# GpSimd takes the weight sums of two of the six seven-product quads in each FFN step

## The chip, the cores and the metric

The kernel runs on one core of a Trainium2 chip. The metric is device time in microseconds of that core, as the median of several runs. The engines that matter are TensorE (PE in the profile), VectorE (DVE), ScalarE (ACT) and GpSimd (POOL); weights come from HBM through DMAs that the SyncE queue (SP) issues. All data is fp32.

## The reference, cut to what matters

One decoder layer on 256 tokens of width 2048: three token mixers (differential attention, retention, attention into memory tokens), an output projection with residual, and then the part that the change touches, a SwiGLU FFN of width 5632:

```python
hf = _rms_norm(x, ffn_norm_g[l])
x = x + (jax.nn.silu(hf @ w_ffn_gate[l]) * (hf @ w_ffn_up[l])) @ w_ffn_down[l]
```

## The kernel before

It is a hand-written program with one instruction stream for each engine; the order of work is the order in the source, and engines wait for each other by semaphores that count up.

A product of fp32 matrices is made of three matmuls (`product`, L1497): each operand is split into a high part (ScalarE copies it to fp32r, `f_hi`) and a rest (VectorE subtracts the high part from the original, in place, `f_raw_rest`, `sum_rest`), and high x high, high x rest and rest x high are added up. The weights are split as they arrive, so each of their elements passes through ScalarE and VectorE once.

The FFN has 11 column blocks of 512. The first (`G_F0`) is made as the mixers' products are; then come ten **steps** (`feed_forward(f)`, f = 1 to 10), and the last block's down projection ends the kernel. A step makes gate and up of block f and the down projection of block f - 1. Its weights come in 12 **units** of 128 x 2048 elements (`quad`, L341) into five buffers; units 0 to 7 hold two row blocks of gate and two of up, units 8 to 11 a quarter of the down weights. TensorE goes through 18 **parts** in this order: N0, S0W, S0T, S1W, S1T, S2W, S2T, N1, S3W, S3T, S4W, S4T, S5W, S5T, D0, D1, D2, D3. N0 and N1 use their unit plainly (8 products of three matmuls), and so do D0 to D3. The other six units are **seven-product quads**: a 2 x 2 block of products is made from seven products in place of eight. Three of the seven use weights as they are (parts SiW, 9 matmuls), four use sums of weight blocks (parts SiT, 12 matmuls).

The sums of quad i are made by VectorE in `sum_first` (L1173: two sums, 1024 elements per partition in one instruction) and `sum_rest` (L1187: two more, 512 each, each built on the one before), into one of three sum buffers. A buffer is free when TensorE has used the sums of the quad three earlier. `sum_done` counts finished quads. The rest of the unit is written over the unit itself, so `low_three` (L1160), which does that for part SiW, waits until the sums of its quad are made; `high_sums` (L713) on ScalarE copies the sums to their high part, and `low_sums` (L1167) subtracts for part SiT. TensorE waits for each part's subtraction in `split_ready` (L1494). After S5T VectorE adds up the products (`products_out`, L1193), and waits there for TensorE.

The GpSimd queue holds small power functions in the mixers and, in the FFN, one adding DMA for each quarter of the down result (L414 to L417), which waits for ScalarE's copy of it out of PSUM (`down_copy`, L718). `down_copy` of D1, D2 and D3 of a step stands in the next step of ScalarE's queue.

Of the kernel before, what the change touches and what calls it, by code (L numbers as in the profile page):

```python
# [29 lines left out]
ALU = mybir.AluOpType  # L30
# [3 lines left out]
P = 128  # L34
# [3 lines left out]
NCOL = 512  # L38
# [9 lines left out]
NF = D_FF // NCOL  # L48
# [9 lines left out]
G_KV, G_MQ, G_PROJ, G_MB, G_DB, G_RB, G_OUT, G_F0, G_F = 0, 32, 48, 144, 192, 240, 288, 320, 336  # L58
# [3 lines left out]
KPAIR = (6, 0, 1, 2, 7, 3, 4, 5)  # L62
UNIT_PART = (0, 1, 3, 5, 7, 8, 10, 12, 14, 15, 16, 17)
PARTS, UNITS, SLOTS, RAWS, SUMS, NS = 18, 12, 5, 5, 3, 6
ALIGN = 8
SUM_PART = (2, 4, 6, 9, 11, 13)
N0, S0W, S0T, S1W, S1T, S2W, S2T, N1, S3W, S3T, S4W, S4T, S5W, S5T, D0, D1, D2, D3 = range(PARTS)
# [15 lines left out]
def program(nc, x, mem, positions, w_in, da_q_norm_g, da_k_norm_g, da_lambda_q1, da_lambda_k1,  # L83
# [6 lines left out]
    with ExitStack() as ctx:  # L90
# [3 lines left out]
        def sem(name):  # L94
            return ctx.enter_context(nc.semaphore(name))
# [71 lines left out]
        f_raw = [tile[f"f_raw{n}"] for n in range(RAWS)]  # L167
        f_rest = [rest[f"f_raw{n}"] for n in range(RAWS)]
        sums = [tile[f"sum{n}"] for n in range(SUMS)]
# [32 lines left out]
        pair_used = sem("pair_used")  # L202
# [32 lines left out]
        f_loaded = [sem(f"f_loaded{n}") for n in range(RAWS)]  # L235
        part_hi, part_lo, part_done = sem("part_hi"), sem("part_lo"), sem("part_done")
        sum_a, sum_b, sum_done = sem("sum_a"), sem("sum_b"), sem("sum_done")
        cmb_f, cmb_split, cmb_f4 = sem("cmb_f"), sem("cmb_split"), sem("cmb_f4")
        p1_out, u2_made, u3_made, u_done = sem("p1_out"), sem("u2_made"), sem("u3_made"), sem("u_done")
        gate_sum, up_sum, silu_done, gated_up = sem("gate_sum"), sem("up_sum"), sem("silu_done"), sem("gated_up")  # L240
# [5 lines left out]
        def part(f, p):  # L246

            return (f - 1) * PARTS + p

        def slot(f, p):  # L250
            return part(f, p) % SLOTS

        def sum_buf(f, i):
            return ((f - 1) * NS + i) % SUMS

        def unit(f, u):

            return (f - 1) * UNITS + u
# [118 lines left out]
        @block.gpsimd  # L377
        def _(pool):
            nc.gpsimd.memset(ident[:], 0.0).then_inc(zeroed, 1)
            nc.gpsimd.memset(mask[:], 0.0).then_inc(zeroed, 1)  # L380
            nc.gpsimd.memset(minus_half[:], -0.5).then_inc(zeroed, 1)
            nc.gpsimd.iota(rel[:], pattern=[[1, 256]], base=0, channel_multiplier=-1,
                           allow_small_or_imprecise_dtypes=True).then_inc(zeroed, 1)
            pool.wait_ge(zeroed, 4)
            nc.gpsimd.affine_select(out=ident[:], in_=ident[:], compare_op=ALU.not_equal, fill=1.0, base=0,
                                    pattern=[[-1, P]], channel_multiplier=1).then_inc(masks, 1)
            nc.gpsimd.affine_select(out=mask[:], in_=mask[:], compare_op=ALU.is_ge, fill=NEG, base=0,
                                    pattern=[[-1, P]], channel_multiplier=1).then_inc(masks, 1)
            nc.gpsimd.affine_select(out=rel[:], in_=rel[:], compare_op=ALU.is_ge, fill=FAR, base=0,
                                    pattern=[[1, 256]], channel_multiplier=-1).then_inc(masks, 1)  # L390

            def row_roots(k):
                for t in range(TB):

                    pool.wait_ge(row_mean, 2 * k + t + 1 if k < 2 else 5)
                    nc.gpsimd.tensor_tensor(row_rstd[:, k, t:t + 1], row_ms[:, k, t:t + 1], minus_half[:, 0:1],
                                            ALU.pow).then_inc(row_root, 1)

            def head_roots(ready, done, i, n):
                pool.wait_ge(ready, i + 1)  # L400
                nc.gpsimd.tensor_tensor(rstd[:, 0:n], ms[:, 0:n], minus_half[:, 0:n], ALU.pow).then_inc(done, 1)

            row_roots(0)
            row_roots(1)
            with pool.Fori(0, MEM_H) as i:
                head_roots(M["mean"], M["root"], i, 4)
            with pool.Fori(0, 4) as i:
                head_roots(A["mean"], A["root"], i, 16)
                head_roots(A["omean"], A["oroot"], i, 4)
            with pool.Fori(0, 4) as i:  # L410
                head_roots(R["omean"], R["oroot"], i, 4)
            row_roots(2)

            for n in range(4 * (NF - 1)):  # L414
                pool.wait_ge(down_out, n + 1)
                pool.dma_start(proj[:, :, (n % 4) * NCOL:(n % 4 + 1) * NCOL], down[n % 2][:],
                               accum_op=ALU.add).then_inc(down_added[n % 2], 16)  # L417


        @block.scalar  # L420
        def _(act):
# [54 lines left out]
            for s in range(32):  # L476
# [8 lines left out]
                if s in (13, 15, 23, 31):  # L485
                    if s == 13:
                        act.wait_ge(row_root, 2)
                    n = (s - 6) // 8 if s == 13 else s // 8
# [27 lines left out]
            with act.Fori(0, MEM_H) as i:  # L516
                for s in range(16):
# [11 lines left out]
                    if s == 6:  # L529
                        act.wait_ge(M["negmax"], i + 1)  # L530
                        for t in range(TB):
                            e = act.activation(pm[:, t, 0:256], at[:, 2, t * 256:(t + 1) * 256], ACT.Exp,
                                               bias=nmx[:, 0, t:t + 1], scale=MEM_D ** -0.5,
                                               accum_out=den[:, 0, t:t + 1])
# [176 lines left out]
                act.activation(f_hi[slot(f, p)][:, 0:3], f_raw[unit(f, u) % RAWS][:, 1:4], ACT.Copy).then_inc(part_hi, 1)  # L711

            def high_sums(f, p, i):  # L713
                act.wait_ge(sum_done, (f - 1) * NS + i + 1)
                slot_free(f, p)
                act.activation(f_hi[slot(f, p)][:], sums[sum_buf(f, i)][:], ACT.Copy).then_inc(part_hi, 1)  # L716

# [57 lines left out]
        def _(v):  # L775
# [318 lines left out]
            for s in range(32):  # L1094
# [4 lines left out]
                if s % 8 == 7:  # L1099
                    n = s // 8  # L1100
# [57 lines left out]
                                ALU.subtract).then_inc(part_lo, 1)  # L1158

            def low_three(f, p, u, i):  # L1160
                v.wait_ge(sum_done, (f - 1) * NS + i + 1)
                v.wait_ge(part_hi, part(f, p) + 1)
                r = unit(f, u) % RAWS
                v.tensor_tensor(f_rest[r][:, 1:4], f_raw[r][:, 1:4], f_hi[slot(f, p)][:, 0:3].bitcast(F32),  # L1164
                                ALU.subtract).then_inc(part_lo, 1)
# [7 lines left out]
            def sum_first(f, i, u):  # L1173

                r, t = f_raw[unit(f, u) % RAWS], sums[sum_buf(f, i)]
                if f == 1 and i == 0:
                    v.wait_ge(cmb_split, 4)
                if (f - 1) * NS + i >= SUMS:
                    e, j = divmod((f - 1) * NS + i - SUMS, NS)
                    v.wait_ge(part_done, part(e + 1, SUM_PART[j]) + 1)  # L1180
                elif i == 2:
                    v.wait_ge(pair_used, G_F0 + 16)
                v.wait_ge(f_loaded[unit(f, u) % RAWS], 32 * (unit(f, u) // RAWS + 1))
                v.tensor_tensor(t[:, 0:2], r[:, 1:4:2], r[:, 0:1].to_broadcast([P, 2, NCOL]),  # L1184
                                ALU.add).then_inc(sum_a, 1)

            def sum_rest(f, i, u):  # L1187
                r, t, n = f_raw[unit(f, u) % RAWS], sums[sum_buf(f, i)], (f - 1) * NS + i + 1
                v.wait_ge(sum_a, n)
                step(v.tensor_tensor(t[:, 2], t[:, 0], r[:, 3], ALU.add), sum_b, n)  # L1190
                v.tensor_tensor(t[:, 3], t[:, 2], r[:, 2], ALU.add).then_inc(sum_done, 1)  # L1191
# [21 lines left out]

            def feed_forward(f):
                sum_first(f, 0, 1)
                low_whole(f, N0, 0)
                sum_rest(f, 0, 1)
                sum_first(f, 1, 2)
                low_three(f, S0W, 1, 0)
                if f == 1:  # L1220
                    activations(G_F0 + 15, U_F0)
                    low_sums(f, S0T, 0)
                    low_acts(f, aT_lo, aT_hi, at[:, 0:2, :])
                    sum_rest(f, 1, 2)
                else:
                    low_sums(f, S0T, 0)
                    sum_rest(f, 1, 2)
                    low_acts(f, aT_lo, aT_hi, at[:, 0:2, :])
                sum_first(f, 2, 3)
                low_three(f, S1W, 2, 1)  # L1230
                low_sums(f, S1T, 1)
                sum_rest(f, 2, 3)
                low_three(f, S2W, 3, 2)
                low_sums(f, S2T, 2)
                sum_first(f, 3, 5)
                low_whole(f, N1, 4)
                sum_rest(f, 3, 5)
                sum_first(f, 4, 6)
                low_three(f, S3W, 5, 3)
                low_sums(f, S3T, 3)  # L1240
                sum_rest(f, 4, 6)
                sum_first(f, 5, 7)
                low_three(f, S4W, 6, 4)
                low_sums(f, S4T, 4)
                sum_rest(f, 5, 7)
                low_three(f, S5W, 7, 5)
                low_sums(f, S5T, 5)
                low_whole(f, D0, 8)
                products_out(f)
                low_whole(f, D1, 9)  # L1250
                low_whole(f, D2, 10)
                gate_and_up(f)
                low_whole(f, D3, 11)
                multiply(f)
# [400 lines left out]
```

## Time and profile before

| | us |
|---|---|
| median of 3 runs | 1638.16 (1637.96 to 1638.16) |
| the profiled execution | 1638.1 |
| its span, first to last instruction | 1636.3 |

| engine | busy us | share of the span |
|---|---|---|
| TensorE, matmuls | 1628.2 | 100% |
| VectorE | 1183.0 | 72% |
| ScalarE | 884.2 | 54% |
| GpSimd | 79.7 | 5% |

Matmuls are pipelined: the profile gives each a duration of about 0.39 us, while they start some 0.23 us apart. TensorE's pace is therefore read from the start of one to the start of the next. The granted TensorE clock is 1.0 over the whole span. The FFN steps lie between 986 and 1605 us.

### The profile page before, as it was taken

The numbers are of one execution on the slowest core, as the hardware profiler recorded it, in microseconds if no ns is written. First come the engines' busy times: TensorE is split into PE (matmuls) and PEld (weight loads), VectorE is DVE, ScalarE is ACT, GpSimd is POOL, SyncE is SP. The second block draws the span as 40 slices with busy tenths as digits, with TensorE's granted clock in tenths as the row PEclk, the third lists the DMA queues.
The fourth block names the chain that finished last, engine by engine and source line by source line (L and its number), as shares of the span: only waits on it lengthen the run. The fifth ranks groups of instructions, "written<-read, shape, count | busy, mean of one in ns | idle before, by whom it ended". The sixth has DMA issues, their size and how long they took to land.

```text
span 1636.3 us, 20500 instructions
## 1 busy us (share of the span) xinstructions
PE 1628.2 (100%) x7412; PEld 1345.8 (82%) x7412; DVE 1183.0 (72%) x1201; ACT 884.2 (54%) x964; POOL 79.7 (5%) x73
## 2 busy tenths in 40 slices
PE   9999999999999999999999999999999999999999
PEld 7888888888888888888888887888888888888887
DVE  5565544554577767655565579999999999999995
ACT  6654544444555554444444564665665666656653
POOL 0000000000011100000000000100100100100101
PEclk9999999999999999999999999999999999999999
DMA  9876556566555555576655566868868868868866
GB/s 335 282 208 193 172 161 181 170 194 191 174 168 166 158 177 167 182 234 193 194 179 186 183 223 203 243 208 252 248 211 249 246 218 243 245 218 246 251 211 177
DMA packets 178002, 341.30 MB, mean 209 GB/s; under 512 B 11792, under 2 KB 16400, under 8 KB 177168
## 3 DMA queue, kind: packets, MB, share of 16 engines
q1 hardware_dynamic: 167056, 319.45, 60.4%
q0 software_dynamic: 10880, 20.97, 7.0%
q8 instruction: 41, 0.67, 0.2%
q14 instruction: 25, 0.20, 0.0%
HBM read 317.31 MB, written 2.10 MB: 195 GB/s over the span
## 4 chain that ended last, share of the span: by engine, by line
PE 97%; DVE 2%; DMA 0%; ACT 0%; issue 0%; SPq 0%; DVEq 0%
PE acc L1284 56%; PE at L1499 8%; PE at L1500 8%; PE at L1501 8%; PE acc L1500 4%; PE acc L1501 4%; PE acc L1499 4%; PE at L1306 2%; DVE sum_rest L1170 1%; PE at L1359 0%; PE at L1344 0%; DMA raw<-in_w_mem_kv 0%; DVE f_raw_rest L1164 0%; DVE sum L1184 0%; ACT f_hi L716 0%
## 5 line engine op out<-in xcount | busy, mean ns | idle before, releaser
L784 DVE TENSOR_TENSOR w_lo<-raw,w_hi 128x1024 fp32r<-128x1024 f32 x332 | 402.8, 1224 | 344.5 <-ACT w_hi L428 342.5
L428 ACT ACTIVATE w_hi<-raw 128x1024 fp32r<-128x1024 f32 x332 | 351.4, 1061 | 424.2 <-PE acc L1284 402.4
L1284 PE MATMUL acc<-w_hi,hT_hi 128*128 128x512 f32 x896 | 354.1, 395 | 0.1
L1284 PE MATMUL acc<-w_hi,hT_lo 128*128 128x512 f32 x896 | 349.1, 390 | 0.0
L1284 PE MATMUL acc<-w_lo,hT_hi 128*128 128x512 f32 x896 | 348.9, 389 | 0.0
L1284 PEld LDWEIGHTS acc<-w_hi,hT_hi 128*128 128x128 f32 x896 | 168.3, 188 | 36.4 <-issue 1.3
L1284 PEld LDWEIGHTS acc<-w_hi,hT_lo 128*128 128x128 f32 x896 | 168.2, 188 | 35.5
L1284 PEld LDWEIGHTS acc<-w_lo,hT_hi 128*128 128x128 f32 x896 | 168.4, 188 | 33.9
L716 ACT ACTIVATE f_hi<-sum 128x2048 fp32r<-128x2048 f32 x60 | 115.3, 1922 | 124.1 <-DVE sum L1191 124.1
L1284 PE MATMUL acc<-w_hi,oT_hi 128*128 128x512 f32 x448 | 176.1, 393 | 1.8 <-DVE oT_lo L803 1.3
L1284 PE MATMUL acc<-w_hi,oT_lo 128*128 128x512 f32 x448 | 174.5, 390 | 0.0
L1284 PE MATMUL acc<-w_lo,oT_hi 128*128 128x512 f32 x448 | 174.4, 389 | 0.0
L1157 DVE TENSOR_TENSOR f_raw_rest<-f_raw,f_hi 128x2048 fp32r<-128x2048 f32 x64 | 145.2, 2283 | 3.7 <-ACT f_hi L706 3.7
L1170 DVE TENSOR_TENSOR sum_rest<-sum,f_hi 128x2048 fp32r<-128x2048 f32 x60 | 137.2, 2287 | 3.9 <-ACT f_hi L716 3.9
L1499 PE MATMUL at<-f_hi,aT_hi 128*128 128x512 f32 x320 | 124.7, 390 | 0.0
L1501 PE MATMUL at<-f_hi,aT_lo 128*128 128x512 f32 x320 | 124.6, 389 | 0.0
L1500 PE MATMUL at<-f_raw_rest,aT_hi 128*128 128x512 f32 x320 | 124.6, 389 | 0.0
L706 ACT ACTIVATE f_hi<-f_raw 128x2048 fp32r<-128x2048 f32 x64 | 119.8, 1904 | 0.3 <-DMA f_raw<-in_w_ffn_up 0.3
L1499 PE MATMUL acc<-f_hi,hT_hi 128*128 128x512 f32 x280 | 110.0, 393 | 0.3 <-DVE f_raw_rest L1157 0.3
L1501 PE MATMUL acc<-f_hi,hT_lo 128*128 128x512 f32 x280 | 109.0, 389 | 0.0
L1164 DVE TENSOR_TENSOR f_raw_rest<-f_raw,f_hi 128x1536 fp32r<-128x1536 f32 x60 | 105.2, 1754 | 0.7
L1284 PEld LDWEIGHTS acc<-w_hi,oT_hi 128*128 128x128 f32 x448 | 84.1, 188 | 19.4 <-issue 1.5
(215 smaller groups left out, 2207.1 us busy)
## 6 DMA issues: line engine op xcount, KB each, us to landing
raw<-in_w_in SPq DMA_DIRECT2D x208, 512.0 KB, 4.1
f_raw<-in_w_ffn_down SPq DMA_DIRECT2D x88, 512.0 KB, 4.7
f_raw<-in_w_ffn_gate SPq DMA_DIRECT2D x80, 512.0 KB, 4.0
f_raw<-in_w_ffn_up SPq DMA_DIRECT2D x80, 512.0 KB, 5.1
proj<-down POOLq DMA_DIRECT2D x40, 512.0 KB, 6.3
raw<-in_w_mem_kv SPq DMA_DIRECT2D x32, 512.0 KB, 6.5
raw<-in_w_out SPq DMA_DIRECT2D x32, 512.0 KB, 3.6
raw<-in_w_o_mem SPq DMA_DIRECT2D x16, 512.0 KB, 4.7
```

Of the source, the lines that this page charges most:

```text
L428: act.activation(w_hi[:, s % RING], raw[:, s % RING], ACT.Copy).then_inc(hi_done, 1)
L706: act.activation(f_hi[slot(f, p)][:], f_raw[unit(f, u) % RAWS][:], ACT.Copy).then_inc(part_hi, 1)
L716: act.activation(f_hi[slot(f, p)][:], sums[sum_buf(f, i)][:], ACT.Copy).then_inc(part_hi, 1)
L784: v.tensor_tensor(w_lo[:, s % RING], raw[:, s % RING], w_hi[:, s % RING].bitcast(F32), ALU.subtract).then_inc(lo_done, 1)
L1157: v.tensor_tensor(f_rest[r][:], f_raw[r][:], f_hi[slot(f, p)][:].bitcast(F32), ALU.subtract).then_inc(part_lo, 1)
L1164: v.tensor_tensor(f_rest[r][:, 1:4], f_raw[r][:, 1:4], f_hi[slot(f, p)][:, 0:3].bitcast(F32), ALU.subtract).then_inc(part_lo, 1)
L1170: v.tensor_tensor(sums_rest[n][:], sums[n][:], f_hi[slot(f, p)][:].bitcast(F32), ALU.subtract).then_inc(part_lo, 1)
L1284: e = pe.matmul(acc[p][:, t, :], a[:, k0 + k, tok], w[:, s % RING, k, :], start=first and k == 0 and n == 0, stop=last and k == 1 and n == 2)
L1306: return pe.transpose(out, src, ident[:])
L1499: pe.matmul(dst, hi, whi, start=first, stop=False)
L1500: pe.matmul(dst, hi, wlo, start=False, stop=False)
L1501: return pe.matmul(dst, lo, whi, start=False, stop=last)
```

## The change

Quads 2 and 5 of each step (`POOL_QUADS`) get their sums from GpSimd, by the same three additions into the same buffers. GpSimd's queue now runs through the steps: the adding DMAs of D1 to D3 of the step before, the sums of quads 2 and 5, the adding DMA of D0. Three new semaphores count GpSimd's sums, VectorE's own count runs over four quads a step, and `low_three` and `high_sums` wait for the count of whichever engine made the quad's sums. VectorE's `sum_first` and `sum_rest` of quads 2 and 5 are gone.

```diff
+POOL_QUADS = (2, 5)
+VECTOR_QUADS = (0, 1, 3, 4)
...
-            for n in range(4 * (NF - 1)):
+            def add_down(n):
                 pool.wait_ge(down_out, n + 1)
                 pool.dma_start(proj[:, :, (n % 4) * NCOL:(n % 4 + 1) * NCOL], down[n % 2][:],
                                accum_op=ALU.add).then_inc(down_added[n % 2], 16)
+
+            def quad_sums(f, i, u):
+                r, t, n = f_raw[unit(f, u) % RAWS], sums[sum_buf(f, i)], pool_count(f, i)
+                if (f - 1) * NS + i >= SUMS:
+                    e, j = divmod((f - 1) * NS + i - SUMS, NS)
+                    pool.wait_ge(part_done, part(e + 1, SUM_PART[j]) + 1)
+                else:
+                    pool.wait_ge(pair_used, G_F0 + 16)
+                pool.wait_ge(f_loaded[unit(f, u) % RAWS], 32 * (unit(f, u) // RAWS + 1))
+                nc.gpsimd.tensor_tensor(t[:, 0:2], r[:, 1:4:2], r[:, 0:1].to_broadcast([P, 2, NCOL]),
+                                        ALU.add).then_inc(pool_a, 1)
+                pool.wait_ge(pool_a, n)
+                nc.gpsimd.tensor_tensor(t[:, 2], t[:, 0], r[:, 3], ALU.add).then_inc(pool_b, 1)
+                pool.wait_ge(pool_b, n)
+                nc.gpsimd.tensor_tensor(t[:, 3], t[:, 2], r[:, 2], ALU.add).then_inc(pool_sums, 1)
+
+            for f in range(1, NF):
+                if f > 1:
+                    for n in range(1, 4):
+                        add_down(4 * (f - 2) + n)
+                quad_sums(f, 2, 3)
+                quad_sums(f, 5, 7)
+                add_down(4 * (f - 1))
+            for n in range(1, 4):
+                add_down(4 * (NF - 2) + n)
...
             def high_sums(f, p, i):
-                act.wait_ge(sum_done, (f - 1) * NS + i + 1)
+                if i in POOL_QUADS:
+                    act.wait_ge(pool_sums, pool_count(f, i))
+                else:
+                    act.wait_ge(sum_done, vector_count(f, i))
...
             def low_three(f, p, u, i):
-                v.wait_ge(sum_done, (f - 1) * NS + i + 1)
+                if i in POOL_QUADS:
+                    v.wait_ge(pool_sums, pool_count(f, i))
+                else:
+                    v.wait_ge(sum_done, vector_count(f, i))
...
-                sum_first(f, 2, 3)
                 low_three(f, S1W, 2, 1)
                 low_sums(f, S1T, 1)
-                sum_rest(f, 2, 3)
                 low_three(f, S2W, 3, 2)
...
-                sum_first(f, 5, 7)
                 low_three(f, S4W, 6, 4)
                 low_sums(f, S4T, 4)
-                sum_rest(f, 5, 7)
                 low_three(f, S5W, 7, 5)
```

## Rows read from the trace of the kernel before

**Rows 1.** The page: busy time of each engine, and the chain that ended last.

```profile
PE 1628.2 (100%) x7412; PEld 1345.8 (82%) x7412; DVE 1183.0 (72%) x1201; ACT 884.2 (54%) x964; POOL 79.7 (5%) x73
...
PE 97%; DVE 2%; DMA 0%; ACT 0%; issue 0%; SPq 0%; DVEq 0%
```

**Rows 2.** Windows of one step: busy by engine, PEclk, DMA share, GB/s.

```profile
1116.00:1178.00 62.00, 62.00 (x279) 51.34 (x278) 58.54 (x45) 38.19 (x31) 4.75 (x4) 1.00 0.79 237
...
1488.00:1550.00 62.00, 62.00 (x279) 51.34 (x278) 58.61 (x44) 38.15 (x31) 5.04 (x5) 1.00 0.79 237
```

**Rows 3.** The chain in order of time: start us, us, what.

```profile
712.38 108.84 PE acc L1284 x480
...
1050.73 0.87 PE at L1306 x8
...
1547.83 0.87 PE at L1306 x8
```

**Rows 4.** Timeline of TensorE, first two steps: start us, us, engine, line, operation.

```profile
986.21 0.39 PE L1499 MATMUL acc<-f_hi,hT_hi 128*128 128x512 f32 x1
...
1050.56 0.71 PE L1306 MATMUL at<-ident,proj 128*128 128x128 f32 x5
...
1112.73 1.03 PE L1306 MATMUL at<-ident,proj 128*128 128x128 f32 x8
```

**Rows 5.** Groups of VectorE by form, one step: busy us, mean ns.

```profile
L1184 DVE TENSOR_TENSOR sum<-f_raw 128x1024 f32<-128x1024 f32 x6 | 7.3, 1218 | 0.0
L1191 DVE TENSOR_TENSOR sum<-sum,f_raw 128x512 f32<-128x512 f32 x6 | 4.2, 692 | 0.2
L1190 DVE TENSOR_TENSOR sum<-sum,f_raw 128x512 f32<-128x512 f32 x6 | 4.1, 683 | 0.0
```

**Rows 6.** Waits of VectorE, second step to end: total us, times, longest.

```profile
DVE proj L1197 <- PE acc L1501: 22.9, 9, 2.6
```

**Rows 7.** Timeline of GpSimd: the last adding DMA ahead of the third step's sums.

```profile
1114.50 1.20 POOL L416 DMA_DIRECT2D proj<-down  x1 [4.26 <-ACT down L724]
```

**Rows 8.** Timeline of VectorE, third step: quad 2, S2W, S5T, products out.

```profile
1116.29 1.21 DVE L1184 TENSOR_TENSOR sum<-f_raw 128x1024 f32<-128x1024 f32 x1
...
1122.74 1.76 DVE L1164 TENSOR_TENSOR f_raw_rest<-f_raw,f_hi 128x1536 fp32r<-128x1536 f32 x1
...
1146.31 2.29 DVE L1170 TENSOR_TENSOR sum_rest<-sum,f_hi 128x2048 fp32r<-128x2048 f32 x1 [0.20 <-ACT f_hi L716]
...
1153.33 0.69 DVE L1197 TENSOR_TENSOR proj<-at,proj 128x512 f32<-128x512 f32 x1 [2.53 <-PE acc L1501]
```

**Rows 9.** Timeline of TensorE, third step: first matmuls of S2W, N1 and S5T.

```profile
1128.58 0.39 PE L1499 MATMUL at<-f_hi,hT_hi 128*128 128x512 f32 x1
...
1133.34 0.39 PE L1499 MATMUL acc<-f_hi,hT_hi 128*128 128x512 f32 x1
...
1150.34 0.39 PE L1499 MATMUL at<-f_hi,cmb_hi 128*128 128x512 f32 x1
```

**Rows 10.** Groups of GpSimd by form: busy us, mean ns.

```profile
L389 POOL TENSOR_SCALAR_AFFINE_SELECT rel<-rel 128x256 f32<-128x256 f32 x1 | 0.4, 404 | 0.0
...
L387 POOL TENSOR_SCALAR_AFFINE_SELECT mask<-mask 128x128 f32<-128x128 f32 x1 | 0.3, 293 | 0.0
```

**Rows 11.** Timeline of GpSimd: powers of 16 and 4 elements.

```profile
342.68 2.90 POOL L401 TENSOR_TENSOR rstd<-ms,minus_half 128x16 f32<-128x16 f32 x1 [51.66 <-DVE ms L810]
451.65 1.01 POOL L401 TENSOR_TENSOR rstd<-ms,minus_half 128x4 f32<-128x4 f32 x1 [106.06 <-DVE ms L810]
456.37 3.95 POOL L401 TENSOR_TENSOR rstd<-ms,minus_half 128x16 f32<-128x16 f32 x1 [3.71 <-DVE ms L810]
```

**Rows 12.** Timeline of GpSimd: an instruction that waits for GpSimd's own last one.

```profile
1.69 0.29 POOL L385 TENSOR_SCALAR_AFFINE_SELECT ident<-ident 128x128 f32<-128x128 f32 x1 [0.16 <-POOL rel L382]
```

**Rows 13.** Timeline of VectorE beside two of those powers.

```profile
342.76 1.22 DVE L784 TENSOR_TENSOR w_lo<-raw,w_hi 128x1024 fp32r<-128x1024 f32 x1 [0.16 <-ACT w_hi L428]
...
456.34 1.23 DVE L784 TENSOR_TENSOR w_lo<-raw,w_hi 128x1024 fp32r<-128x1024 f32 x1
```

More of the change, by code:

```diff
@@ L237, in program @@
         sum_a, sum_b, sum_done = sem("sum_a"), sem("sum_b"), sem("sum_done")
+        pool_a, pool_b, pool_sums = sem("pool_a"), sem("pool_b"), sem("pool_sums")
         cmb_f, cmb_split, cmb_f4 = sem("cmb_f"), sem("cmb_split"), sem("cmb_f4")
@@ L254, in sum_buf, with vector_count, pool_count @@
             return ((f - 1) * NS + i) % SUMS
+        def vector_count(f, i):
+            return (f - 1) * len(VECTOR_QUADS) + VECTOR_QUADS.index(i) + 1
+        def pool_count(f, i):
+            return (f - 1) * len(POOL_QUADS) + POOL_QUADS.index(i) + 1
         def unit(f, u):
@@ L1180, in sum_first @@
                     v.wait_ge(part_done, part(e + 1, SUM_PART[j]) + 1)
-                elif i == 2:
-                    v.wait_ge(pair_used, G_F0 + 16)
                 v.wait_ge(f_loaded[unit(f, u) % RAWS], 32 * (unit(f, u) // RAWS + 1))
@@ L1187, in sum_rest @@
             def sum_rest(f, i, u):
-                r, t, n = f_raw[unit(f, u) % RAWS], sums[sum_buf(f, i)], (f - 1) * NS + i + 1
+                r, t, n = f_raw[unit(f, u) % RAWS], sums[sum_buf(f, i)], vector_count(f, i)
                 v.wait_ge(sum_a, n)
```

## The prediction

> **What bounds the kernel now.** Read the page's busy line and chain first: TensorE is busy for the whole span, VectorE for 72% of it, and the chain that ended last is 97% TensorE and 2% VectorE [rows 1]. These are averages, and the change touches only the ten FFN steps, so the next view is the windows of single steps. In a 62 us window of a step TensorE is busy for 62.00 us and VectorE for 58.5 us [rows 2]: VectorE is nearly full, which makes relieving it look worth while, yet TensorE has no gap. Whether TensorE also runs at its own pace is read from the chain: outside the FFN, 480 matmuls follow each other in 108.84 us, 0.2268 us each, and one set of eight transposes takes 0.87 us. A step has 270 matmuls (24 in each of N0, N1 and D0 to D3, 9 in each weight part, 12 in each sum part) and eight transposes: 270 x 0.2268 + 0.87 = 62.1 us. The chain passes the transposes of the second and of the tenth step at 1050.73 and 1547.83, so a step lasts 497.1 / 8 = 62.14 us [rows 3]. From the second step on nothing but TensorE's own pace sets the time, and a faster VectorE can give nothing there.
>
> Only the first step is longer. It starts at 986.21 and ends where the second's transposes start, 1050.56: 64.35 us, against 1112.73 - 1050.56 = 62.17 us for the next [rows 4]. **The most that the change can win is thus 2.2 us**, 0.13%. A measurement of this kernel can tell about 0.2%, 3.3 us, from no change, so the question is only whether the change is harmless or costs something.
>
> **What is removed.** A quad's sums are three VectorE instructions: 1218 + 692 + 683 ns = 2.59 us [rows 5]. Two quads of six leave VectorE: 5.18 us a step, from a queue that has only about 3.6 us of idle time in 62.1, 2.5 of which are one wait for TensorE ahead of `products_out` (22.9 us in nine steps) [rows 2, 6]. That wait matters below: once in each step VectorE is brought back into step with TensorE, so what VectorE loses or wins in one step isn't carried into the next.
>
> **What is added, and what waits for it.** GpSimd makes the same three sums, in its own queue. Quad 2 stands behind the last `add_down` of the step before; that transfer's issue ends at 1114.50 + 1.20 = 1115.70, about when VectorE starts the same sums now, 1116.29 [rows 7, 8]. Quad 5 needs the buffer that quad 2 leaves when S2T ends, 1133.34 [rows 9]. Behind quad 5 stands one `add_down`, whose input comes after D0, at 1150.34 + 36 x 0.2268 = 1158.5 [rows 9]; the DMA's move past the sums costs nothing while quad 5 takes under 25 us. The waits for `pool_sums` are met in two queues: VectorE's `low_three` of S2W (at 1122.74 now [rows 8]) and of S5W, behind which all its later work is queued, and ScalarE's `high_sums`, behind which the next copies stand. TensorE reaches S2W at 1128.58 [rows 9]. So if GpSimd worked beside VectorE undisturbed, a quad 2 that started at 1115.70 could take 1128.58 - 1.76 - 1115.70 = 11.1 us before TensorE felt it, and quad 5, due at S5W (1150.34 - 9 x 0.2268 = 1148.30), 1148.30 - 1.76 - 1133.34 = 13.2 us.
>
> **What GpSimd's sums cost.** No row has a GpSimd addition of this size. Its nearest rows are the two affine selects that read one tensor: 404 ns for 256 elements per partition, 293 ns for 128. That is 0.87 ns per element and 0.18 us fixed [rows 10]. A quad has 1024 + 512 + 512 = 2048 elements in three instructions. At the pace of one stream it takes 3 x 0.18 + 2048 x 0.87 / 1000 = 2.3 us; if the two inputs are read one after the other, 3 x 0.18 + 2048 x 1.73 / 1000 = 4.1 us; if the output takes its turn too, 5.9 us. The far bound is the power function, (2.90 - 1.01) / 12 = 0.157 us for each element of a row [rows 11], 320 us a quad; I leave it out of the sum, as an addition is nearer to a select (one pass over the elements) than to a power. I take 4.1 us, because the sum has two input tensors where the select has one, and keep 2.3 and 5.9 for the range. Between its own dependent instructions GpSimd sat idle for 0.16 us [rows 12]; two such gaps add 0.32 us.
>
> **Whether it lies beside VectorE's work.** This decides the case, and the trace has one hint. Three of the four 16-wide powers start 0.03 us after a VectorE subtraction of two SBUF tensors (456.37 after 456.34, which ends at 457.57) and take 3.95 to 3.96 us; the fourth starts 0.08 us ahead of such a subtraction (342.68, 342.76) and takes 2.90 us [rows 11, 13]. The difference, 1.05 us, is most of what was left of the subtraction. So GpSimd stood still while VectorE read two SBUF tensors. That the reverse holds isn't shown: that power read only 16 elements per input, and the subtraction behind it took the usual 1.22 us. The Trainium skill says so in "SBUF — State Buffer", section "Who interferes with whom": a VectorE instruction with two SBUF inputs contends with a GpSimd instruction that reads SBUF, and the one that comes second is blocked until the first ends. The trace agrees in the one direction it has, with its 1.05 us.
>
> Almost all of VectorE's FFN work is of that kind, subtractions of one SBUF tensor from another. If the two engines exclude each other, a quad's 4.1 us are lost to VectorE in any order of turns: either GpSimd runs and VectorE stands, or VectorE goes first and stands later, at the `low_three` that waits for `pool_sums`. I then count the quad at 4.1 + 0.32 = 4.42 us, and VectorE falls behind by 4.42 - 2.59 = 1.83 us per quad, 3.66 us a step.
>
> **How much of that TensorE feels.** VectorE finishes the subtraction for S5T at 1146.31 + 2.29 = 1148.60; TensorE starts S5T at 1150.34 [rows 8, 9]. That lead, 1.74 us, is the cover of this edit, and since VectorE is brought into step once a step it is there afresh each time. What is over it holds TensorE up: 3.66 - 1.74 = 1.92 us a step. In the first step there is less lead, but less work around quad 2 as well; I count it like the others. Ten steps give 19.2 us. The profiled execution takes 1638.1 us, 1.8 more than its span, and stands at the median of the runs, 1638.16. **Forecast: 1638.1 + 19.2 = 1657.3 us.** With the two ends for a quad: 2.3 us gives a lag of 0.1 us a step, all covered, 1638 us; 5.9 us gives 2 x (6.2 - 2.59) - 1.74 = 5.5 us a step, 1693 us.
>
> The Trainium skill has a price in "GPSIMD Engine Reference", section "3.1 Elementwise — side-by-side cycle accounting": 4497 ns for an addition of 2048 fp32 elements on GpSimd, as against 2293 ns on VectorE. By that figure in place of 4.1 us a quad would be some 4.8 us with the gaps, the loss 2.7 us a step and the time an estimated 1665 us.
>
> **The rivals.**
> *Not slower: GpSimd doesn't hold VectorE up.* For it: the subtraction behind the 2.90 us power kept its 1.22 us [rows 13]. Against it: the 1.05 us. Then a quad has 11 us of room and needs about 4.4; nothing is late, and the first step may give back up to 2.2 us: 1635.9 to 1638.5 us, most likely 1637.
> *Blocked, but short.* The lag stays under the lead while a quad takes less than 2.59 + 1.74 / 2 = 3.46 us with its gaps. The one-stream pace (2.6 us) would do it. Time 1638 us, within 0.2%. Against it: two inputs.
> *Late sums.* Without any blocking the sums are simply slow, over 11 us a quad; VectorE and ScalarE wait for `pool_sums`. At 15 us it costs 3.9 us for quad 2 and 1.8 for quad 5 in each step, 1638 + 57 = 1695 us. Only the power rows speak for such a pace.
> *The change does nothing at all* can't be: VectorE's instructions are gone from its queue; that their going is worth nothing is the first rival.
>
> **How the numbers follow.** Forecast, 0.69: the likeliest one's own range is 1642 to 1690. No hold-up, 0.22. Blocked but short, 0.05. Late sums, 0.04. Faster by over 0.2% would need more than the 2.2 us there is to win: 0.01, as a remainder of the first rival. Within 0.2%: 0.26 from the first two rivals. Slower: 0.73. The range reaches down to the first rival, 1636, as it holds more than 2 in 10, and up to 1680, where a quad costs GpSimd some 5.2 us; above that I leave out the last part of the forecast's range and the late sums, about 0.1.
>
> **What would show it.** Right: GpSimd's sums at 1.1 us for 512 and 2.0 us for 1024 elements, or more; VectorE subtractions stretched, or with idle time released by GpSimd, around them; TensorE waiting in S4W to S5T of each step for a VectorE subtraction; steps of about 64 us in place of 62.14; the wait ahead of `products_out` shrunk from 2.5 us. Wrong: VectorE's subtractions at 1.76 and 2.29 us beside running GpSimd sums, TensorE with no gap, and VectorE merely idle for 5 us more in a step. Also wrong, if the time rises: TensorE's wait at S2W or S5W ending on GpSimd with unstretched VectorE instructions ahead of it.

## The result, and the profile after

The changed kernel takes 1666.2 us (median; 1665.57 to 1666.61) against 1638.16 us: ratio 1.0169, 95% interval 1.0152 to 1.0187. It is slower by 28 us, 9 us more than the forecast's 19.2. The profiled execution's span is 1663.8 us, 27.5 more than before.

The page of the changed kernel, busy line and chain, to be read beside [rows 1]:

```profile
PE 1636.8 (98%) x7412; PEld 1343.9 (81%) x7412; DVE 1204.5 (72%) x1141; ACT 883.1 (53%) x964; POOL 251.3 (15%) x133
...
PE 74%; DVE 12%; POOL 5%; issue 4%; ACT 3%; DMA 1%; SPq 0%; DVEq 0%; POOLq 0%; ACTq 0%
```

VectorE has 60 instructions fewer and is busy 21.5 us longer. TensorE's share of the chain has fallen from 97% to 74%; VectorE has 12%, and GpSimd, ScalarE and issue time have most of the rest. Nothing of this says yet who held up whom. One step of the changed kernel in the window view (columns as in [rows 2]):

```profile
1184.00:1249.00 65.00, 63.09 (x280) 51.25 (x279) 60.88 (x40) 38.26 (x31) 22.03 (x10) 1.00 0.76 227
```

TensorE is now idle for 1.9 us in 65. The timeline of GpSimd in that step, the fourth (from the last adding DMA ahead of the sums to the next one):

```profile
1184.29 1.20 POOL L425 DMA_DIRECT2D proj<-down  x1 [4.26 <-ACT down L761]
1185.04 2.89 POOL L436 TENSOR_TENSOR sum<-f_raw 128x1024 f32<-128x1024 f32 x1
1188.01 2.71 POOL L439 TENSOR_TENSOR sum<-sum,f_raw 128x512 f32<-128x512 f32 x1
1190.80 3.22 POOL L441 TENSOR_TENSOR sum<-sum,f_raw 128x512 f32<-128x512 f32 x1
1203.37 2.99 POOL L436 TENSOR_TENSOR sum<-f_raw 128x1024 f32<-128x1024 f32 x1 [9.36 <-PE acc L1535]
1206.44 2.69 POOL L439 TENSOR_TENSOR sum<-sum,f_raw 128x512 f32<-128x512 f32 x1
1209.21 3.21 POOL L441 TENSOR_TENSOR sum<-sum,f_raw 128x512 f32<-128x512 f32 x1
...
1249.20 1.20 POOL L425 DMA_DIRECT2D proj<-down  x1 [4.27 <-ACT down L761]
```

The two DMAs are one step apart: 64.91 us, against 62.14 before [rows 3], a loss of 2.77 us, and nine steps are like this one. The first step, by TensorE's timeline of its first matmul and the next step's transposes,

```profile
985.99 0.39 PE L1533 MATMUL acc<-f_hi,hT_hi 128*128 128x512 f32 x1
...
1052.70 1.03 PE L1340 MATMUL at<-ident,proj 128*128 128x128 f32 x8
```

takes 66.71 us where it took 64.35 [rows 4]. Together they lose 9 x 2.77 + 2.36 = 27.3 us, nearly all of the span's 27.5. VectorE's timeline of the same step (subtractions usually take 1.75 us for 1536 elements and 2.28 for 2048, a sum of 512 takes 0.68):

```profile
1186.38 3.17 DVE L1204 TENSOR_TENSOR f_raw_rest<-f_raw,f_hi 128x1536 fp32r<-128x1536 f32 x1 [0.22 <-ACT f_hi L745]
1189.48 3.39 DVE L1210 TENSOR_TENSOR sum_rest<-sum,f_hi 128x2048 fp32r<-128x2048 f32 x1
1194.05 1.76 DVE L1204 TENSOR_TENSOR f_raw_rest<-f_raw,f_hi 128x1536 fp32r<-128x1536 f32 x1 [1.18 <-POOL sum L441]
...
1204.01 3.97 DVE L1204 TENSOR_TENSOR f_raw_rest<-f_raw,f_hi 128x1536 fp32r<-128x1536 f32 x1
1207.90 3.38 DVE L1210 TENSOR_TENSOR sum_rest<-sum,f_hi 128x2048 fp32r<-128x2048 f32 x1
1211.20 1.77 DVE L1228 TENSOR_TENSOR sum<-sum,f_raw 128x512 f32<-128x512 f32 x1
...
1213.74 1.76 DVE L1204 TENSOR_TENSOR f_raw_rest<-f_raw,f_hi 128x1536 fp32r<-128x1536 f32 x1
1215.68 2.29 DVE L1210 TENSOR_TENSOR sum_rest<-sum,f_hi 128x2048 fp32r<-128x2048 f32 x1 [0.19 <-ACT f_hi L753]
...
1219.56 2.28 DVE L1210 TENSOR_TENSOR sum_rest<-sum,f_hi 128x2048 fp32r<-128x2048 f32 x1
...
1225.92 0.69 DVE L1235 TENSOR_TENSOR proj<-at,proj 128x512 f32<-128x512 f32 x1 [1.87 <-PE acc L1535]
```

Laid side by side, the two timelines read as turns. GpSimd's second sum starts at 1188.01 and stands until VectorE's 3.17 us subtraction ends at 1189.55; it then runs and ends at 1190.72. VectorE's next subtraction is issued at 1189.48, stands for 1.1 us, to within 0.13 us of that end, and runs its usual 2.28 us, to 1192.87. GpSimd's third sum, issued at 1190.80, stands until 1192.87 and ends at 1194.02; VectorE's `low_three` waits for it (1.18 us, released by GpSimd) and starts at 1194.05. What the instructions are over their usual time, with that wait, is what VectorE loses: 1.42 + 1.11 + 1.18 = 3.71 us to quad 2 and 2.22 + 1.10 + 1.09 = 4.41 us to quad 5, 8.1 us a step for 5.18 us saved. TensorE, same step, where it starts late:

```profile
1211.33 0.50 PE L1533 MATMUL at<-f_hi,cmb_hi 128*128 128x512 f32 x1 [0.57 <-DVE sum_rest L1210]
...
1215.55 0.50 PE L1533 MATMUL at<-f_hi,hT_hi 128*128 128x512 f32 x1 [1.19 <-DVE f_raw_rest L1204]
...
1218.03 0.50 PE L1533 MATMUL at<-f_hi,cmb_hi 128*128 128x512 f32 x1
...
1222.92 0.39 PE L1533 MATMUL at<-f_hi,cmb_hi 128*128 128x512 f32 x1
```

These are the first matmuls of S3T, S4W, S4T and S5T. From the start of one part to the start of the next, TensorE is 0.72, 1.5 and 0.4 us late against its usual pace in the first three, each time until VectorE's subtraction has ended; it doesn't wait in S5W or S5T.

### The profile page after: what moved, and what is told of

Read it like the earlier page. It is cut to its first block, busy times and chain, and to the rows that moved or that the text cites. A ratio compares the mean times of both kernels' runs of the same rounds, so it can differ in the third digit from the quotient of the medians.

```text
span 1663.8 us, 20500 instructions
## 1 busy us (share of the span) xinstructions
PE 1636.8 (98%) x7412; PEld 1343.9 (81%) x7412; DVE 1204.5 (72%) x1141; ACT 883.1 (53%) x964; POOL 251.3 (15%) x133
## 4 chain that ended last, share of the span: by engine, by line
PE 74%; DVE 12%; POOL 5%; issue 4%; ACT 3%; DMA 1%; SPq 0%; DVEq 0%; POOLq 0%; ACTq 0%
PE acc L1318 53%; PE at L1533 5%; PE at L1535 5%; PE at L1534 5%; DVE sum_rest L1210 4%; DVE f_raw_rest L1204 2%; ACT f_hi L753 2%; DVE sum L1222 2%; POOL sum L441 2%; PE at L1340 1%; DVE f_raw_rest L1194 1%; DVE sum L1228 1%; POOL sum L439 1%; POOL sum L436 1%; POOL proj L425 1%
## 5 line engine op out<-in xcount | busy, mean ns | idle before, releaser
L1210 DVE TENSOR_TENSOR sum_rest<-sum,f_hi 128x2048 fp32r<-128x2048 f32 x60 | 159.1, 2652 | 3.8 <-ACT f_hi L753 3.8
L1204 DVE TENSOR_TENSOR f_raw_rest<-f_raw,f_hi 128x1536 fp32r<-128x1536 f32 x60 | 139.5, 2325 | 13.0 <-POOL sum L441 10.6
L410 POOL TENSOR_TENSOR rstd<-ms,minus_half 128x4 f32<-128x4 f32 (+1 forms) x16 | 26.9, 1682 | 612.9 <-DVE ms L847 612.9
```

The source lines that it names most:

```text
L1210: v.tensor_tensor(sums_rest[n][:], sums[n][:], f_hi[slot(f, p)][:].bitcast(F32), ALU.subtract).then_inc(part_lo, 1)
```

## The experiments

Two theories. **Exclusion**: a GpSimd addition and a VectorE instruction with two SBUF inputs can't run at the same time, so GpSimd's sums cost VectorE their own duration wherever they meet. **Late sums**: GpSimd is merely slow (9 us from issue to end of a quad), and what costs is the wait for `pool_sums`.

**Quad 2 alone.**

```diff
-POOL_QUADS = (2, 5)
-VECTOR_QUADS = (0, 1, 3, 4)
+POOL_QUADS = (2,)
+VECTOR_QUADS = (0, 1, 3, 4, 5)
...
-                quad_sums(f, 5, 7)
...
+                sum_first(f, 5, 7)
                 low_three(f, S4W, 6, 4)
                 low_sums(f, S4T, 4)
+                sum_rest(f, 5, 7)
```

> GpSimd makes quad 2's sums only; VectorE keeps quad 5's. Theory of exclusion (a GpSimd addition and a VectorE subtraction of two SBUF tensors can't run together; in the changed kernel quad 2 stretched VectorE's instructions by 1.42 + 1.10 us and made it wait 1.18 us, 3.70 us, against 2.59 us saved): VectorE falls 1.1 us behind per step, every lead from S2T on is at least 1.74 us, TensorE doesn't wait: 1638 us, give or take 1.5 for the first step. Theory of late sums (GpSimd's quad takes 9 us whatever VectorE does, and what costs is the wait for pool_sums, 1.18 us per step and all of it at quad 2): the loss stays with this half, about 1.2 us a step or more, 1650 us or above.

Measured: 1638.24 us, ratio 1.0001 (0.9991 to 1.0010). From its VectorE timeline, S2W and `products_out` of one step:

```profile
1122.61 1.76 DVE L1203 TENSOR_TENSOR f_raw_rest<-f_raw,f_hi 128x1536 fp32r<-128x1536 f32 x1 [1.18 <-POOL sum L441]
...
1151.74 0.69 DVE L1234 TENSOR_TENSOR proj<-at,proj 128x512 f32<-128x512 f32 x1 [1.07 <-PE acc L1536]
```

The wait for GpSimd's sum is there, 1.18 us as in the changed kernel, and the time is that of before. TensorE's matmuls wait for no other engine in the steps; the wait ahead of `products_out` has shrunk from 2.53 [rows 8] to 1.07 us, so VectorE ends S5T and D0 some 1.5 us later, inside its lead. So the wait for `pool_sums` isn't what costs.

**Quad 5 alone.** The same edit the other way: `POOL_QUADS = (5,)`, and VectorE makes quad 2's sums where it did before.

> GpSimd makes quad 5's sums only; VectorE keeps quad 2's. Exclusion, with the lag counted where it peaks: quad 5's additions stretch VectorE by 4.4 us between S3W and S4T, where only the first of its three saved sums (1.13 us) has been saved yet; 3.3 us of lag at S4W against a lead of 2.75 us before: 0.5 to 1 us a step, 1643 to 1648 us. Exclusion with the lag counted at S5T alone, as the forecast did it: 4.4 - 2.59 = 1.8 us against a lead of 1.74 us, 1639 us. Late sums: nobody waited for quad 5's sums in the changed kernel, so 1638 us.

Measured: 1651.87 us, ratio 1.0081 (1.0065 to 1.0098). Half the change costs about half the loss, and it is the half whose sums nobody waited for. Its VectorE timeline, and TensorE's first matmuls of S4W and S4T:

```profile
1203.31 4.49 DVE L1209 TENSOR_TENSOR sum_rest<-sum,f_hi 128x2048 fp32r<-128x2048 f32 x1
1207.72 1.77 DVE L1229 TENSOR_TENSOR sum<-sum,f_raw 128x512 f32<-128x512 f32 x1
1209.53 1.67 DVE L1230 TENSOR_TENSOR sum<-sum,f_raw 128x512 f32<-128x512 f32 x1
```

```profile
1213.05 0.50 PE L1536 MATMUL at<-f_hi,hT_hi 128*128 128x512 f32 x1 [0.39 <-DVE f_raw_rest L1203]
1215.54 0.50 PE L1536 MATMUL at<-f_hi,cmb_hi 128*128 128x512 f32 x1
```

VectorE loses 2.21 + 1.09 + 0.98 = 4.3 us, and TensorE waits at S4W and S4T. The lag counted where it peaks had the mechanism. Its figure, 1643 to 1648, was too low: at S4T the lead is smaller still, a step takes 63.28 us (1.14 more than before), and the first step alone loses 3.3 us. Counting at S5T alone would have given 1639.

**Additions that nobody waits for.**

```diff
+            def other_work(f, i, u):
...
+                src = rel[:].unsqueeze(1).to_broadcast([P, 2, 256])
+                for k in range(4):
+                    if n > 1 or k > 0:
+                        pool.wait_ge(pool_sums, 4 * (n - 1) + k)
+                    nc.gpsimd.tensor_tensor(g_mem[:], src, src, ALU.add).then_inc(pool_sums, 1)
```

> The kernel before, with VectorE making all six quads' sums, and beside it GpSimd adding constants that no one uses (rel + rel into g_mem, both idle in the FFN): four additions of 512 elements at the place of quad 2's sums and four at quad 5's. No engine waits for them. Exclusion: each addition takes about 1.1 us from VectorE, 8.8 us a step with nothing saved; against the 1.74 us lead some 7 us a step, about 1708 us, with stretched VectorE subtractions. Late sums: nobody waits, 1638 us.

Measured: 1684.57 us, ratio 1.0283 (1.0262 to 1.0304). GpSimd's group and two of VectorE's stretched subtractions:

```profile
L432 POOL TENSOR_TENSOR g_mem<-rel 128x512 f32<-128x512 f32 x80 | 153.7, 1922 | 134.4 <-PE acc L1526 98.1 <-PE acc L1309 31.6
```

```profile
1193.42 2.59 DVE L1189 TENSOR_TENSOR f_raw_rest<-f_raw,f_hi 128x1536 fp32r<-128x1536 f32 x1
1195.94 3.12 DVE L1195 TENSOR_TENSOR sum_rest<-sum,f_hi 128x2048 fp32r<-128x2048 f32 x1
```

No data passes between the engines, and VectorE is stretched all the same: exclusion, shown by itself. The size was off. An addition that met one of these instructions took 0.84 us from VectorE, not 1.1, and the loss is 46 us and not 70. These additions read one small tensor twice where the sums read two; which difference makes them cheaper wasn't tried.

**Writes alone.** The same places, with eight memsets of 512 elements each.

```diff
-                    nc.gpsimd.tensor_tensor(g_mem[:], src, src, ALU.add).then_inc(pool_sums, 1)
+                    nc.gpsimd.memset(g_mem[:], 0.0).then_inc(pool_sums, 1)
```

> As the run with unrelated additions, but GpSimd only writes: sixteen memsets of 512 elements a step into the same idle tile, eight at each place, no input read. If only GpSimd's reads get in the way of VectorE's second SBUF input: 1638 us, no VectorE instruction stretched. If any GpSimd instruction that touches SBUF does, each microsecond of memset is lost to VectorE: at some 0.5 us each 8 us a step, about 1700 us.

Measured: 1638.27 us, ratio 1.0000 (0.9991 to 1.0010). GpSimd's group, and VectorE's subtractions in steps two to ten:

```profile
L431 POOL MEMSET g_mem<- 128x512 f32 x160 | 88.8, 555 | 174.7 <-PE acc L1525 135.1 <-PE acc L1308 31.6
```

```profile
L1194 DVE TENSOR_TENSOR sum_rest<-sum,f_hi 128x2048 fp32r<-128x2048 f32 x53 | 121.2, 2287 | 3.5 <-ACT f_hi L740 3.5
...
L1188 DVE TENSOR_TENSOR f_raw_rest<-f_raw,f_hi 128x1536 fp32r<-128x1536 f32 x53 | 92.9, 1753 | 0.6
```

8.9 us of writing in each step, and no subtraction is longer. The Trainium skill says in "SBUF — State Buffer", section "Who interferes with whom", that a VectorE instruction with two SBUF inputs contends with a GpSimd instruction that reads SBUF and not with one that only writes it. Both halves agree with these runs, +46 us and none.

**One input.** Eight copies at each place, in place of the four additions (`tensor_copy(g_mem[:], src)`).

> As the run with unrelated additions, with eight copies of 512 elements (one input read, one output) at each of the two places in place of four additions. Exclusion by reads: a copy reads 512 elements where an addition reads 1024, so it should take about half as much from VectorE, some 0.4 us each; sixteen of them about the 6 us a step that eight additions took, near 1680 us. If only additions with two inputs get in the way: 1638 us.

Measured, in one execution: 1680.22 us. VectorE's timeline:

```profile
1194.64 2.70 DVE L1196 TENSOR_TENSOR sum_rest<-sum,f_hi 128x2048 fp32r<-128x2048 f32 x1
1197.26 1.10 DVE L1216 TENSOR_TENSOR sum<-sum,f_raw 128x512 f32<-128x512 f32 x1
```

Its sums of 512 elements go from 0.68 to 1.10 us and its 2048 subtractions from 2.28 to 2.70: 0.42 us for a copy, half of an addition's 0.84. As the memsets took nothing, the charge goes by what GpSimd reads.

**Beside PSUM inputs.** Two of the unrelated additions a step, started when S5T ends.

```diff
+            def other_work(f):
...
+                pool.wait_ge(part_done, part(f, S5T) + 1)
+                for k in range(2):
...
+                    nc.gpsimd.tensor_tensor(g_mem[:], src, src, ALU.add).then_inc(pool_sums, 1)
```

> The kernel before with two unrelated additions of 512 elements a step, started when S5T ends, beside the four VectorE instructions of products_out, each of which reads one input from PSUM and one from SBUF. Exclusion only for two SBUF inputs: those four keep 0.68 to 0.69 us, the additions take their undisturbed time, and only the subtraction for D1 behind them may be stretched, by up to 0.8 us, against a lead of 0.3 us: 1638 to 1644 us. Exclusion for every VectorE instruction that reads SBUF: the four are stretched by about 1.7 us together and TensorE waits in D1: 1650 us or above.

Measured, in one execution: 1638.4 us. GpSimd's group, then GpSimd's and VectorE's timelines:

```profile
L426 POOL TENSOR_TENSOR g_mem<-rel 128x512 f32<-128x512 f32 x20 | 20.7, 1037 | 413.3 <-PE acc L1519 412.5
```

```profile
1091.55 2.15 POOL L426 TENSOR_TENSOR g_mem<-rel 128x512 f32<-128x512 f32 x2 [37.65 <-PE acc L1519]
```

```profile
1091.56 0.69 DVE L1215 TENSOR_TENSOR proj<-at,proj 128x512 f32<-128x512 f32 x1 [2.56 <-PE acc L1519]
1092.29 0.69 DVE L1216 TENSOR_TENSOR proj<-at,proj 128x512 f32<-128x512 f32 x1
1092.89 0.68 DVE L1217 TENSOR_TENSOR proj<-at,proj 128x512 f32<-128x512 f32 x1
```

The two additions take 2.15 us beside VectorE instructions that read PSUM and one SBUF tensor; these keep their 0.69 us, so neither engine stands. This is also the undisturbed price of an addition of 512 elements: 1.04 us on average over the twenty.

**The sums left out.**

```diff
-                nc.gpsimd.tensor_tensor(t[:, 0:2], r[:, 1:4:2], r[:, 0:1].to_broadcast([P, 2, NCOL]),
-                                        ALU.add).then_inc(pool_a, 1)
...
+                nc.gpsimd.memset(t[:], 0.0).then_inc(pool_sums, 1)
```

> The changed kernel with quads 2 and 5 given zeros for sums: one memset of 2048 elements by GpSimd stands where its three additions were, so the additions of these two quads are left out and VectorE is as free as the change was to make it. If relieving VectorE is worth only what the first step loses to it: 1636 to 1638 us. If VectorE's load cost TensorE anything in the other nine steps, lower, 1630 us or less. If GpSimd's writes or the handing over by semaphores cost: above 1640 us.

Measured: 1636.19 us, ratio 0.9986 (0.9977 to 0.9996), 2.1 us under the 1638.31 of the kernel before in the same comparison. A step's window:

```profile
1116.00:1178.00 62.00, 62.00 (x279) 51.30 (x279) 54.02 (x39) 38.66 (x31) 8.30 (x7) 1.00 0.79 238
```

VectorE has 4.5 us more idle time in the step [rows 2], and TensorE, full before, is full still. The gain lies in the first step, by TensorE's first matmul and the next step's transposes:

```profile
988.09 0.39 PE L1528 MATMUL acc<-f_hi,hT_hi 128*128 128x512 f32 x1
...
1050.29 1.04 PE L1335 MATMUL at<-ident,proj 128*128 128x128 f32 x8
```

That is 62.20 us where it was 64.35 [rows 4]. The adding DMAs stand where the change put them and the semaphores are handed over as in the change, so neither of these costs anything; nor did the DMAs' place cost anything beside the memsets.

**Quad 5 later.**

```diff
+                if i == 5:
+                    pool.wait_ge(part_done, part(f, N1) + 1)
                 pool.wait_ge(f_loaded[unit(f, u) % RAWS], 32 * (unit(f, u) // RAWS + 1))
```

> The changed kernel, with GpSimd's sums of quad 5 held back until TensorE has finished N1 (5.4 us after S2T). Exclusion with the lag counted where it peaks: the same microseconds are taken from VectorE, but later, behind the subtraction for S3T and partly behind that for S4W; the lag is then 1.1 - 1.13 + 2.2 = 2.2 us at S4W (lead 2.75), 3.3 at S4T (lead 2.6) and 2.9 at S5T (lead 1.74), so TensorE loses about 1.2 us a step in place of 2.77: 1650 to 1655 us. Exclusion with only the sum of the lag mattering: 1666 us as before. Late sums: sums made later can only cost more, 1666 us or above.

Measured: 1659.06 us, ratio 1.0122 (1.0105 to 1.0138). VectorE around quad 5, then TensorE at S4T:

```profile
1208.13 3.85 DVE L1206 TENSOR_TENSOR f_raw_rest<-f_raw,f_hi 128x1536 fp32r<-128x1536 f32 x1
1211.91 3.38 DVE L1212 TENSOR_TENSOR sum_rest<-sum,f_hi 128x2048 fp32r<-128x2048 f32 x1
...
1216.47 1.76 DVE L1206 TENSOR_TENSOR f_raw_rest<-f_raw,f_hi 128x1536 fp32r<-128x1536 f32 x1 [1.18 <-POOL sum L443]
```

```profile
1215.35 0.50 PE L1535 MATMUL at<-f_hi,cmb_hi 128*128 128x512 f32 x1 [0.95 <-DVE sum_rest L1212]
```

VectorE loses the same amount to quad 5 (2.10 + 1.10 + 1.18 = 4.4 us), some 5 us later, and waiting longer makes the kernel 7 us faster than the change. So the place of the loss decides, not its sum alone, and late sums are refuted once more. The gain fell short of the expectation, 1650 to 1655. VectorE was 1.5 us behind after quad 2, not 1.1: without its own sum ahead of S1W it waits 0.22 us there for ScalarE, whose copy ends when it always did, and small gaps make up the rest. At S5T, set beside the step before the change as in the table below, it is 3.5 us behind, not 2.9; over the lead of 1.74 that is 1.8 us, and S5T, not S4T, sets this step, which takes 64.08 us.

No version that makes all the sums is faster than the kernel before; 2.1 us is all that there is to win with the two quads' sums gone altogether.

## Why the prediction came out as it did

*What bounds the kernel, and the ceiling of 2.2 us*: held. Leaving the sums out gave 2.1 us, in the first step.

*The price of a sum*: the estimate from the select rows was 0.18 + 512 x 1.73 / 1000 = 1.07 us for 512 elements; undisturbed it is 1.04. For a quad 4.42 us were counted; VectorE lost 3.71 to quad 2 and 4.41 to quad 5.

*Exclusion in both directions*: held. The 1.05 us of [rows 11] was the same thing seen from GpSimd's side. The turns in the changed kernel's timelines show both, to within some 0.1 us. The Trainium skill states in "SBUF — State Buffer", section "Who interferes with whom", that the second one is blocked until the first ends; the turns agree with it.

*The lag at S5T*: forecast 3.66 us; measured 3.45 (below). That the two lie so close is partly luck. VectorE lost 8.1 us a step to the two quads where 8.8 were counted, but fell another 0.5 us behind by small waits and gaps that the forecast had at nothing, 0.22 of them the wait for ScalarE ahead of S1W.

*"That lead, 1.74 us, is the cover of this edit"*: this is the step that failed. The forecast set the net lag of the whole step against the lead at its last part. Quad 5's sums start as soon as S2T frees their buffer, and their cost falls on VectorE between S3W and the sums of quad 4, while `sum_rest` of quad 5, half of what the quad saves, was queued only after S4T. Between the two the lag exceeds that at the end by more than the lead does (at S4T by 1.74 us against 0.85). The instructions of the kernel before that are needed to see it, VectorE's subtractions for S3T, S4W and S4T, and TensorE's first matmuls of these parts:

```profile
1134.37 2.28 DVE L1170 TENSOR_TENSOR sum_rest<-sum,f_hi 128x2048 fp32r<-128x2048 f32 x1
...
1139.04 1.75 DVE L1164 TENSOR_TENSOR f_raw_rest<-f_raw,f_hi 128x1536 fp32r<-128x1536 f32 x1
1140.71 2.28 DVE L1170 TENSOR_TENSOR sum_rest<-sum,f_hi 128x2048 fp32r<-128x2048 f32 x1
...
1140.82 0.39 PE L1499 MATMUL at<-f_hi,cmb_hi 128*128 128x512 f32 x1
...
1143.54 0.39 PE L1499 MATMUL at<-f_hi,hT_hi 128*128 128x512 f32 x1
...
1145.58 0.39 PE L1499 MATMUL at<-f_hi,cmb_hi 128*128 128x512 f32 x1
```

The third step of before starts at 1112.73 [rows 4] and the fourth of the changed kernel at 1182.52, so 69.79 us are taken off the latter's times. Lead is TensorE's start less VectorE's end, before; lag is VectorE's end after, less 69.79, less its end before. The last column is lag less lead, by how much TensorE has to be late by then:

| part | lead before, us | lag after, us | lag less lead, us |
|---|---|---|---|
| S3T | 1140.82 - 1136.65 = 4.17 | 1141.49 - 1136.65 = 4.84 | 0.67 |
| S4W | 1143.54 - 1140.79 = 2.75 | 1145.71 - 1140.79 = 4.92 | 2.17 |
| S4T | 1145.58 - 1142.99 = 2.59 | 1148.18 - 1142.99 = 5.19 | 2.60 |
| S5T | 1150.34 - 1148.60 = 1.74 | 1152.05 - 1148.60 = 3.45 | 1.71 |

The largest entry, 2.60 us at S4T, sets the step; with the matmuls' slower restart after each wait it makes the 2.77 us measured. The last line is the one that the forecast took, 1.92 us forecast for 1.71. Ten steps of 1.92 us against 2.36 + 9 x 2.77 is the whole difference between 19.2 and 27.3 us. The runs on quad 5 confirm it: alone it costs at S4W and S4T, and moved later, past the subtraction for S3T, it costs less.

*What would show it*: the stretched subtractions, the sums' durations, the longer steps (64.9 us for "about 64") and the shrunken wait (1.87 us) are there; TensorE's waits lie in S3T to S4T and not as far as S5T.

*The price in the Trainium skill*, "GPSIMD Engine Reference", section "3.1 Elementwise — side-by-side cycle accounting", 4497 ns for 2048 elements, led to an estimate of 1665 us, near 1666.2; but that estimate used the same lead at S5T, so part of the nearness is chance. Twenty undisturbed additions at 1.04 us for 512 elements come near that figure: four make 4.15 us, of one tensor read twice.

*The rivals*: no hold-up is refuted by the unrelated additions; blocked but short by the price, 3.71 and 4.41 us a quad where it needed less than 3.46; late sums by quad 2 alone, where VectorE waits for GpSimd at no cost, and by quad 5 later.

## What to carry to other kernels

Before work is moved from VectorE to GpSimd, look at what VectorE does beside it. In these runs GpSimd's additions cost nothing beside VectorE instructions that read one SBUF tensor, and its memsets nothing at all; beside subtractions or additions of two SBUF tensors an addition cost VectorE 0.84 to 1.10 us for 1.04 us of its own, and quad 5 cost 4.4 us for 2.59 us saved. Where a loss and a saving fall at different places of a queue, the lag has to be set against the consumer's lead at every part between them, not only at the end. And before an engine is relieved, look whether anything waits for it: here a VectorE at 94% of a step was worth 2.1 us in all.

## What the runs showed of the hardware that wasn't expected

With work queued on both, GpSimd and VectorE took turns here, instruction by instruction, and neither was starved: in quad 5 of the step shown, three sums and three VectorE instructions alternate. An addition of one tensor to itself takes 0.84 us from VectorE for 512 elements, one of two different tensors 1.10, a copy 0.42 and a memset nothing. The addition's whole undisturbed duration is 1.04 us; why one kind costs less than that and the other about that was left open.
